# Product-key experts: dense products over all experts replaced by gathered rows of the picked ones

**Profile.** How to read it: one execution, slowest core, us unless ns; L and a number is a source line. 1 busy time by engine, 2 the same in 40 slices (tenths; PEclk the granted TensorE clock), 3 DMA queues, 4 the chain that set the end, 5 groups by cost and what they waited for, 6 DMA issues and landing times. The chain is left out here.

```text
span 7986.2 us, 108008 instructions
## 1 busy us (share of the span) xinstructions
PE 6687.4 (84%) x41806; PEld 6111.1 (77%) x41806; DVE 4571.6 (57%) x9073; ACT 1854.1 (23%) x1782; POOL 95.1 (1%) x36
## 2 busy tenths in 40 slices
PE   7677767469899999999677767776388999999998
PEld 1566657446899999999666666675356999999998
DVE  0455553976455555555555555546965555555555
ACT  0122231125222222222211112211144222222221
POOL 0000000100000000000000000001100000000000
PEclk9788878755999999999788989987655999999999
DMA  7110001012322222222000000010023222222221
GB/s 271 40 32 32 30 22 44 30 63 126 137 97 97 99 102 102 97 97 78 23 19 19 23 24 30 19 44 30 18 105 154 102 102 97 97 97 97 97 97 63
DMA packets 243134, 589.11 MB, mean 74 GB/s; under 512 B 12016, under 2 KB 184304, under 8 KB 202096
## 3 DMA queue, kind: packets, MB, share of 16 engines
q1 hardware_dynamic: 242928, 586.34, 19.8%
HBM read 495.60 MB, written 90.70 MB: 73 GB/s over the span
## 5 line engine op out<-in xcount | busy, mean ns | idle before, releaser
L1916 DVE SCALAR_TENSOR_TENSOR residual<-psum,modulation,residual 128x320 f32<-128x320 f32 (+2 forms) x3072 | 1160.2, 433 | 1090.2 <-PE psum L187 1090.2
L187 PE MATMUL psum<-peer_in_hi,dense_u_hi 128*128 128x320 f32 x4096 | 934.6, 309 | 47.9 <-DVE dense_u_lo L1894 47.9
L187 PE MATMUL psum<-peer_in_lo,dense_u_hi 128*128 128x320 f32 x4096 | 934.3, 309 | 0.0
L187 PE MATMUL psum<-peer_in_hi,dense_u_lo 128*128 128x320 f32 x4096 | 934.0, 309 | 0.0
L187 PE MATMUL psum<-dense_a_hi,dense_v_lo 128*128 128x320 f32 x4096 | 933.3, 309 | 0.0
L187 PE MATMUL psum<-dense_a_hi,dense_v_hi 128*128 128x320 f32 x4096 | 933.2, 309 | 0.0
L187 PE MATMUL psum<-dense_a_lo,dense_v_hi 128*128 128x320 f32 x4096 | 933.1, 309 | 0.0
L187 PEld LDWEIGHTS psum<-peer_in_hi,dense_u_hi 128*128 128x128 f32 x4096 | 685.9, 188 | 48.9 <-DVE dense_u_lo L1894 48.9
L187 PEld LDWEIGHTS psum<-peer_in_lo,dense_u_hi 128*128 128x128 f32 x4096 | 685.9, 188 | 0.0
L187 PEld LDWEIGHTS psum<-peer_in_hi,dense_u_lo 128*128 128x128 f32 x4096 | 685.8, 188 | 0.0
L187 PEld LDWEIGHTS psum<-dense_a_hi,dense_v_hi 128*128 128x128 f32 x4096 | 685.0, 188 | 0.0
(11 more groups left out here) (320 smaller groups left out, 9923.0 us busy)
## 6 DMA issues: line engine op xcount, KB each, us to landing
dense_u<-in_peer_u SPq DMA_DIRECT2D x128, 1024.0 KB, 8.5
dense_v<-in_peer_v SPq DMA_DIRECT2D x128, 1024.0 KB, 7.0
gate_matrix<-gate_stage SPq DMA_DIRECT2D x20, 4096.0 KB, 11.1
dense_g<-gate_matrix SPq DMA_DIRECT2D x128, 640.0 KB, 5.0
mod_w<-in_w_mod SPq DMA_DIRECT2D x24, 2048.0 KB, 7.7
gdn_w<-in_gdn_w_in SPq DMA_DIRECT2D x48, 512.0 KB, 3.3
ssd_w<-in_ssd_w_in SPq DMA_DIRECT2D x40, 512.0 KB, 3.3
top_w<-in_peer_w_q SPq DMA_DIRECT2D x32, 512.0 KB, 3.6
```

Of the source, the lines that this page charges most:

```text
L187: last = nc.tensor.matmul(out[:, b], lhsT, rhs[:, b * BANKED:(b + 1) * BANKED], start=start and n == 0, stop=stop and n == 2)
L1916: last = nc.vector.scalar_tensor_tensor(x, ps[:, 2 + t % 2, at:at + hi - lo], k.mod[:, layer, 5, t, s:s + 1], x, ALU.mult, ALU.add)
```

**Starting point.**

- median of three runs: 7993.25 us
- the profiled execution, its span: 7986.2 us
- TensorE matmul busy: 6687.4 us (84%)
- weight loads busy: 6111.1 us (77%)
- VectorE busy: 4571.6 us (57%)
- ScalarE busy: 1854.1 us (23%)
- GpSimd busy: 95.1 us (1%)
- moved by DMA: 589.11 MB
- mean granted TensorE clock: 0.879

**Computes.**

```python
def peer(h, w_q, keys, u_tab, v_tab):
    def block(xb):
        q = (xb @ w_q).reshape(t, PEER_HEADS, 2, PEER_HALF)
        s = jnp.einsum('thsk,shnk->thsn', q, keys)
        sv, si = lax.top_k(s, PEER_TOPK)
        comb = (sv[:, :, 0, :, None] + sv[:, :, 1, None, :]).reshape(t, PEER_HEADS, PEER_TOPK * PEER_TOPK)
        cv, ci = lax.top_k(comb, PEER_TOPK)
        ...
        eid = (i1 * N_KEYS + i2).reshape(t, PEER_HEADS * PEER_TOPK)
        gate = jax.nn.softmax(cv, axis=-1).reshape(t, PEER_HEADS * PEER_TOPK)
        u = jnp.take(u_tab, eid, axis=0)
        act = jax.nn.gelu(jnp.einsum('td,ted->te', xb, u), approximate=False) * gate
        vv = jnp.take(v_tab, eid, axis=0)
        return jnp.einsum('te,ted->td', act, vv)
    return lax.map(block, xt).reshape(b, n, D)
```

**Patch.** The three phases become two. The first turns the expert input to tokens first (128 tokens on the partitions, 1024 features beside each other). The second runs head by head, and within a head in 20 steps of four picks: GpSimd's indirect DMA fetches for each of 128 tokens the row of its pick, 8 KB with the row of U and the row of V, into one of eight buffers; VectorE multiplies and adds each U row with its token into a dot product; ScalarE applies the GELU to four of them; VectorE multiplies by the gates; ScalarE makes a diagonal matrix of each weight; TensorE multiplies it in plain float32 with the V rows and sums over the 16 picks of a chunk in PSUM. VectorE adds the sums of a head to those kept in SBUF, and these are turned back and added to the residual at the end of the layer. The retrieval of the next head is spread over the steps of the present one. On the host the two tables are laid side by side. Of the new ones this is the core.

```diff
+HALF_K2 = TOPK * TOPK
+RING = 8
+GROUP = 4
+STEPS = NC * TOPK // GROUP
+PER_UNIT = TOPK // GROUP
+TURNS = NC * TOPK // RING
+RETRIEVE_AFTER = {7: 0, 10: 1, 13: 2, 16: 3, 19: 4}
+WEIGH_AFTER = {8: 0, 11: 1, 14: 2, 17: 3, 0: 4}
...
+def peer_gather_phase(k, layer, parts, xt):
     nc, d = k.nc, k.dram
...
+    uv = d[f"peer_uv{layer}"]
     with ExitStack() as ctx:
...
+        eid, gate = sb("expert", [P, NC, TOPK], U32), sb("gate", [P, NC, TOPK])
+        rows = sb("rows", [P, RING, 2 * D])
+        dots, gelu, weight = (sb(n, [P, NC, TOPK]) for n in ("dots", "gelu", "weight"))
+        diag = sb("diagonal", [P, RING, P])
+        acc = sb("sum", [P, NC, D])
...
+        def _(pool):
+            for i in range(PH):
+                for c in range(NC):
+                    pool.wait_ge(picked, NC * i + c + 1)
+                    for s in range(TOPK):
+                        n = c * TOPK + s
+                        pool.wait_ge(row_free[n % RING], TURNS * i + n // RING + 1)
+                        nc.gpsimd.indirect_dma_start(
+                            out=rows[:, n % RING], out_offset=None, in_=uv,
+                            in_offset=bass.IndirectOffsetOnAxis(ap=eid[:, c, s:s + 1], axis=0),
+                            bounds_check=NE - 1).then_inc(landed[n % RING], 16)
         @block.tensor
         def _(pe):
...
+            def sums(i, step):
+                c = step // PER_UNIT
+                slot = 2 + c % 2
+                if step % PER_UNIT == 0:
+                    pe.wait_ge(flushed, NC * i + max(c, 1))
+                for n in range(step * GROUP, (step + 1) * GROUP):
+                    r, s = n % RING, n % TOPK
+                    pe.wait_ge(diag_ready, NC * TOPK * i + n + 1)
+                    for b in range(2):
+                        last = nc.tensor.matmul(ps[:, slot, b * D // 2:(b + 1) * D // 2], diag[:, r],
+                                                rows[:, r, D + b * D // 2:D + (b + 1) * D // 2],
+                                                start=(s == 0), stop=(s == TOPK - 1))
+                    last.then_inc(row_free[r], 1)
+                if step % PER_UNIT == PER_UNIT - 1:
+                    pe.wait_ge(row_free[r], TURNS * i + n // RING + 2)
+                    pe.sem_inc(summed, 1)
+            def head(i, more):
+                for step in range(STEPS):
+                    sums(i, step)
+                    if more and step == 0:
+                        project(i + 1, 0)
+                    if more and step == 2:
+                        scores(i + 1, 0)
+                        project(i + 1, 1)
+                    if more and step == 4:
+                        scores(i + 1, 1)
...
+            def powers(h, c):
+                act.wait_ge(centred, NC * h + c + 1)
+                nc.scalar.activation(power[:], shifted[:], ACT.Exp).then_inc(powered, 1)
+            def activate(i, step):
+                c, s = step // PER_UNIT, step % PER_UNIT * GROUP
+                act.wait_ge(dotted, STEPS * i + step + 1)
+                nc.scalar.activation(gelu[:, c, s:s + GROUP], dots[:, c, s:s + GROUP], ACT.Gelu
+                                     ).then_inc(activated, 1)
+            def diagonals(i, step):
+                c = step // PER_UNIT
+                act.wait_ge(weighted, STEPS * i + step + 1)
+                for n in range(step * GROUP, (step + 1) * GROUP):
+                    s = n % TOPK
+                    nc.scalar.activation(diag[:, n % RING], k.c("ident"), ACT.Copy, scale=weight[:, c, s:s + 1]
+                                         ).then_inc(diag_ready, 1)
+            def head(i, more):
+                if more:
+                    high(i + 1, 0)
+                for step in range(STEPS):
+                    if step == 0:
+                        powers(i, 4)
+                    if more and step - 1 in RETRIEVE_AFTER:
+                        powers(i + 1, RETRIEVE_AFTER[step - 1])
+                    activate(i, step)
+                    if step:
+                        diagonals(i, step - 1)
...
+                diagonals(i, STEPS - 1)
...
+            def top16(values, width, top, where):
+                nc.vector.max(top[:, 0:8], values)
+                dve.drain()
+                nc.vector.match_replace(spare[:, 0:width], top[:, 0:8], values, 4 * NEG)
+                nc.vector.max_index(where[:, 0:8], top[:, 0:8], values)
+                dve.drain()
+                nc.vector.max(top[:, 8:16], spare[:, 0:width])
+                dve.drain()
+                nc.vector.max_index(where[:, 8:16], top[:, 8:16], spare[:, 0:width])
+            def retrieve(h, c):
+                if c == 0:
+                    dve.wait_ge(score_ready, 2 * h + 2)
+                    dve.sem_inc(scores_seen, 1)
                 for s in range(2):
+                    top16(score[:, s, c], NK, best[:, s], index[:, s])
+                dve.drain()
+                nc.vector.tensor_tensor(comb[:].rearrange("p (a b) -> p a b", b=TOPK),
+                                        bcast(best[:, 0], 2, [P, TOPK, TOPK]), bcast(best[:, 1], 1, [P, TOPK, TOPK]),
+                                        ALU.add)
                 nc.vector.tensor_copy(indexf[:], index[:])
                 dve.drain()
+                top16(comb[:], HALF_K2, cv, ci)
+                nc.vector.tensor_tensor(shifted[:], cv[:], cv[:, 0:1].to_broadcast([P, TOPK]), ALU.subtract
+                                        ).then_inc(centred, 1)
+                dve.drain()
                 nc.vector.tensor_scalar(place[:, 0], ci[:], 4, None, ALU.logical_shift_right)
                 nc.vector.tensor_scalar(place[:, 1], ci[:], TOPK - 1, None, ALU.bitwise_and)
                 dve.drain()
                 nc.vector.tensor_copy(placef[:], place[:])
                 dve.drain()
+                nc.vector.tensor_tensor(hit[:].rearrange("p s r a -> p (s r) a"),
+                                        bcast(placef[:].rearrange("p s r -> p (s r)"), 2, [P, 2 * TOPK, TOPK]),
+                                        bcast(k.c("iota")[:, 0:TOPK], 1, [P, 2 * TOPK, TOPK]), ALU.is_equal)
+                dve.drain()
+                nc.vector.tensor_tensor(hit[:], hit[:], bcast(indexf[:], 2, [P, 2, TOPK, TOPK]), ALU.mult)
+                dve.drain()
+                nc.vector.tensor_reduce(number[:].rearrange("p s r -> p (s r)"),
+                                        hit[:].rearrange("p s r a -> p (s r) a"), AX.X, ALU.add)
+                dve.drain()
+                nc.vector.scalar_tensor_tensor(eid[:, c], number[:, 0], float(NK), number[:, 1], ALU.mult, ALU.add
+                                               ).then_inc(picked, 1)
+            def softmax(h, c):
+                dve.wait_ge(powered, NC * h + c + 1)
+                nc.vector.tensor_reduce(total[:], power[:], AX.X, ALU.add)
                 dve.drain()
                 nc.vector.reciprocal(total[:], total[:])
                 dve.drain()
+                nc.vector.tensor_scalar(gate[:, c], power[:], total[:, 0:1], None, ALU.mult)
+                dve.drain()
+            def products(i, step):
+                c = step // PER_UNIT
+                for n in range(step * GROUP, (step + 1) * GROUP):
+                    r, s = n % RING, n % TOPK
+                    dve.wait_ge(landed[r], 16 * (TURNS * i + n // RING + 1))
+                    last = nc.vector.tensor_tensor_reduce(rows[:, r, 0:D], rows[:, r, 0:D], xt[:, c], 1.0, 0.0,
+                                                          ALU.mult, ALU.add, dots[:, c, s:s + 1])
+                last.then_inc(dotted, 1)
...
+            def weigh(i, step):
+                c, s = step // PER_UNIT, step % PER_UNIT * GROUP
+                dve.wait_ge(activated, STEPS * i + step + 1)
+                nc.vector.tensor_tensor(weight[:, c, s:s + GROUP], gelu[:, c, s:s + GROUP], gate[:, c, s:s + GROUP],
+                                        ALU.mult).then_inc(weighted, 1)
+            def flush(i, c):
+                dve.wait_ge(summed, NC * i + c + 1)
+                nc.vector.tensor_tensor(acc[:, c], acc[:, c], ps[:, 2 + c % 2], ALU.add).then_inc(flushed, 1)
+            def head(i, more):
+                for step in range(STEPS):
+                    products(i, step)
+                    if step:
+                        weigh(i, step - 1)
+                    if step == STEPS - 1:
+                        weigh(i, step)
+                    if step == 0:
+                        softmax(i, 4)
+                    if more and step == 0:
+                        low(i + 1, 0)
+                    if more and step == 3:
+                        low(i + 1, 1)
+                    if step % PER_UNIT == 2 and step > PER_UNIT:
+                        flush(i, step // PER_UNIT - 1)
+                    if more and step in RETRIEVE_AFTER:
+                        retrieve(i + 1, RETRIEVE_AFTER[step])
+                    if more and step and step in WEIGH_AFTER:
```

(219 more changed lines are left out.)

264 lines of the change are left out of this document (removed).

**After the run.** Change in run time: +21.4%.

The changed kernel takes 9712.99 us, median of four runs (9689.56 to 9720.15), against 7993.99 us: a ratio of 1.2144, 95% interval 1.2127 to 1.2162. It is 1719 us slower.

The account below looks back on a forecast made before the run. The prediction took the serial ring of gathers, dot products, weights and sums as the bound: 320 steps of 21 us, 6720, plus 3006 outside and 160 for first retrievals, turns and ends, about 9900 us, range 9200 to 11100 us.

Parts of the forecast that it names:

- eight buffers and a lag of one step leave only one step of gathers in flight: Expert stage: a step's rows come free only after the next step's GELU; 21 us a step, 320 steps, 6720 us.
- the 160: Expert stages, beside the 320 steps: 160 us forecast for the first retrievals, turns and ends.
- 3006: Outside the expert stages: 3006 us of the kernel before, forecast to stay.
- First gather, about 5 us and about 1 for the issue: Start of each step: first 1 MB gather about 5 us, plus about 1 for GpSimd's issue, estimated without a row.
- Three more rows at 2.9 us, about 9: Each step's other three 1 MB gathers, forecast to follow the first at 2.9 us each, about 9 us.
- Last dot product 1.2 us: VectorE, after a step's last gather: about 1.2 us, reckoned from 1.49 us for 1280 columns.
- Sums of the first row about 2.8 us: TensorE, two plain fp32 products of 512 columns: 1.75 us at full clock, about 2.8 at 0.63.
- GELU, weighting, diagonal and semaphores about 2 us: ScalarE and VectorE work and signalling between dot products and sums in each step: about 2 us.
- free-flowing gathers: Expert stage: gathers flow without the loop at about 2.9 us a row, about 6900 us; chance of faster 0.07.
- The rate of the gathers: Expert stage rival: DMA bandwidth sets the pace; half-size rows would halve the stage, about 6500 us; no chance given.
- Gathers or sums as such: Expert stage rivals: row gathers or TensorE's sums set the pace; without the lag still above 9400 us; no chance given.
- The next head's retrieval, some 10 us of VectorE: VectorE, beside each head's steps: some 10 us of retrieval for the next head, forecast to hide behind the transfers.

**Why the prediction was right.**

**The cause of the slowdown.** The change made the kernel slower, 9713 us against 7994, because its expert stage is a serial ring and not because of the work it holds. The eight buffers hold the rows of two steps, and the weights of a step are made only after the dot products of the next one (the lag), so only one step of gathers can be in flight. Each step of four picks waits for its gathers, then pays dot product, weights, diagonals, first sums and next issue one after another, with no gather in flight for the last 6.3 us. With only the lag taken out (weights and diagonals made from a step's own dot products at once) the kernel took 7187 us, 2526 us less for identical work, and 10% less than the kernel before. More buffers do the same: with the value table left out, so that a row has 4 KB, and the lag kept, sixteen buffers instead of eight took the kernel from 8601 to 6234 us.

**The step that carried it.** The prediction reckoned that eight buffers and a lag of one step leave only one step of gathers in flight, priced a step at 21 us and took 320 of them. Measured is 20.5 us a step, the mean of the first layer, and 6720 us for the two stages against 6720 + 160 forecast. A layer's stage is 160 such steps and about 75 us for its start and end, so 150 us in all beside the 160. Outside the stages it is 2986 us against 3006.

**The terms, each beside its measurement** in one step of 20.6 us.

- First gather, about 5 us and about 1 for the issue: 5.66 us from the start of the issue to the first dot product. The 1 us, an estimate without a row, is the 1.00 us of each issue's line, and the trace's shortest landing after an issue is 5.4 us. The Trainium skill's page DMA: Bandwidth & Descriptors, section "Anatomy of one DMA — SWDGE (gpsimd) path", fits a GpSimd transfer as about 2.0 us plus bytes over 436 GB/s, 4.4 us for 1 MB. With the measured 1.0 us of the issue added, an estimate from that page's figure, it would be 5.4, and the trace agrees.
- Three more rows at 2.9 us, about 9: 8.62 us, at 3.69, 2.48 and 2.45. The 2.9 had no row behind it: the two plain loads that the prediction read, 3.6 us for 512 KB and 4.8 for 1024, give 2.4 us per MB. The last two rows landed nearly at that, and the mean of the three is 2.87.
- Last dot product 1.2 us: 1.15.
- Sums of the first row about 2.8 us, at a granted clock of 0.63, and GELU, weighting, diagonal and semaphores about 2 us. Together 4.8: measured are 0.66 us up to the first sums, since the GELU of the step whose weights are due has long been done, and 4.50 us from there to the next issue, together 5.2. The clock was not an average but a sequence. After some 12 us of idle time the first row met the lower level, its weight loads 0.86 us apart, and the faster level came only for the rows behind it. These rows hardly held anything: after the issue at 2498.61 us the next three followed 1.71 to 1.72 us apart; in other steps, as at 2332.96 us, the second issue waited up to about a microsecond more. With the second product of each row left out, 1.73 us a step went, two such intervals of 0.86. So the first row's four intervals are about 3.4 us and the rest of this pair about 1.7, an estimate from these intervals.

The term that was too small is therefore that of the first sums, 3.4 us where 2.8 were forecast, by its clock. The others were each up to 0.4 us too high. These errors partly cancelled, so that 21 us came nearer to 20.6 than the single terms earned; that much is luck, the ring itself is not.

**The other side.** The prediction named free-flowing gathers as the way to a faster kernel, about 6900 us. That is where the kernel goes when the lag is gone: 7187 us. The way was rightly named, and rightly held unlikely for the code as it stands, whose order excludes it: GpSimd waits 4545 us for TensorE in the trace.

**Rivals that fell.** The rate of the gathers: with half the bytes only 1112 of the stages' 6720 us went. Gathers or sums as such: their amount was the same when the lag was taken out and 2526 us went. TensorE's sums are busy 2902 us, more than any other group, and still only the first row's part of each step was on the path: with half of all sums left out the kernel took 9158 us, 555 us less.

**What hides.** The next head's retrieval, some 10 us of VectorE, did hide: in one step it ran from 2514.11 to about 2524.0 us, and the next rows landed at 2524.8. The last head of the first layer, which has no retrieval beside it, took 21.1 us a step, the six heads before it 21.0 to 21.2 (18 of 20 steps each, the change of heads left out). It hid only because the ring was slow: with the lag gone the same heads took 12.7 to 13.1 us a step and the last one 11.3, with the DMA engines busy for 0.95 of the time.

**Left open.** Now and then one issue comes about 3 us late, as at 2526.93 us, when its row had been free for about 3 us. This one follows a step with a retrieval, but that is not the cause: in both layers it is the 114th, 220th, 326th, 432nd and 538th gather, every 106, wherever these fall in a step. What happens there no run told.

**What to carry to other kernels.**

When a stage is turned into a ring of buffers, count how many buffers are still held when the last load of a step lands: those that wait for a result of the following step don't prefetch anything. Write down one turn of the ring from issue to issue and multiply. The mark of such a ring is that no engine is busy for much more than half of the time while each waits for the next. A software lag that hides 0.3 us (VectorE's wait for the GELU with the lag gone was 0.27 us) can cost four buffers, and here that was 8 us a step.

**What the runs showed of the hardware.**

An indirect DMA of 128 rows of 8 KB takes 1.00 us on GpSimd (median; the longest took 2.05), and issues that have nothing to wait for follow each other every 1.3 to 1.7 us (2319.15 and 2320.46 us with half of the sums left out, 2500.33 and 2502.05 us in the changed kernel). The last gathers of a step landed 2.45 to 2.48 us apart, which would be 1048576 B / 2.46 us = 426 GB/s; but several gathers were in flight at once, and what the DMA engines moved was 389 GB/s at a share of 0.97 (2504.30 to 2507.96 us) and 373 GB/s at 0.89 in the 4 us after. With the lag gone they moved 337 GB/s at 0.86 over 400 us, and 374 GB/s at 0.95 over 200 us of the last head. The section "Where 436 GB/s comes from" of the Trainium skill's page DMA: Bandwidth & Descriptors says that the HBM side binds such transfers at about 358 GB/s, half of what a stack gives to two cores. Here one core ran, and it moved more, 374 and 389 GB/s; the measurement decides.

TensorE's weight loads show the two clock levels within a step: the first ones after the idle time follow each other by 0.86 us, the later ones by 0.43 (start us, duration):

```profile
2515.72 0.34 PEld L1597 LDWEIGHTS psum<-gather_rows,gather_diagonal 128*128 128x128 f32 x1 [0.52 <-issue]
2516.57 0.34 PEld L1597 LDWEIGHTS psum<-gather_rows,gather_diagonal 128*128 128x128 f32 x1 [0.52 <-issue]
...
2518.24 0.19 PEld L1597 LDWEIGHTS psum<-gather_rows,gather_diagonal 128*128 128x128 f32 x1 [0.47 <-issue]
2518.67 0.19 PEld L1597 LDWEIGHTS psum<-gather_rows,gather_diagonal 128*128 128x128 f32 x1 [0.24 <-issue]
```

The ratio is 2, that of the two levels, 2.4 and 1.2 GHz. The granted clock (third from right) is 0.50 in the first stretch of these sums and 1.00 in the second:

```profile
2514.70:2518.20 3.50, 3.50 (x4) 1.51 (x5) 3.05 (x16) 2.11 (x4) 0.00 (x0) 0.50 0.00 0
2518.30:2523.50 5.20, 5.20 (x13) 2.03 (x11) 4.59 (x15) 1.50 (x2) 2.88 (x3) 1.00 0.49 159
```

A mean granted clock such as 0.74 over many steps says nothing of which rows were the slow ones; here it was the first of a step, the one on the path.
